# Order of the halo's product, the reciprocals and the rounding of x1 around the output projection

### What does this kernel compute?

```python
mix = sliding_window_attention(x, w_qkv, b_qkv, sinks, w_o)   # window 128, 16 heads of 64, 2 KV heads
x = layer_norm(ALPHA * x + mix, ln1_g, ln1_b)
ple = (p @ ple_w) * sigmoid(x @ ple_gate_w + ple_gate_b)
ffn = conv_ffn(x, w_up, conv_w, conv_b, w_down)               # d_ff 2816, conv over 3 tokens
x = layer_norm(ALPHA * x + ffn + ple, ln2_g, ln2_b)
```

### What does the change do?

On TensorE the halo's product with V comes before pair 7's, and the turn of the halo's output before that of pair 7's reciprocals. ScalarE copies pair 6's reciprocals before the exponentials of the sinks of pair 7, and rounds pair 6's output before the next weight copy. VectorE computes pair 7's reciprocals after pair 6's division and the halo's quotient before pair 6's low part. The projection's first wait asks for six pairs and not seven, and a wait for each of the last two stands inside. In the norm, the last z tile is turned between the second and third matmul of an embedding product; ScalarE scales, shifts and rounds x1 straight from the turned tile, VectorE repeats the scaling in the bank before it subtracts; `ple_out(1, 1)` and the copy of gate weight 3 move behind x1's second block; four dummy matmuls, not five, stand ahead of the first turn of x1.

```diff
--- before.py
+++ after.py
@@ -53,7 +53,7 @@
 ALIGN = 16
 RAW = 6
 SPLIT = 6
-WARM_START, WARM_LN1 = 9, 5
+WARM_START, WARM_LN1 = 9, 4
 ACTS = LATE
 SUMS_FROM = 6
 OUT_PARTS = [(0, 0, HALF), (0, HALF, D), (1, 0, HALF), (1, HALF, HALF + HALF // 2), (1, HALF + HALF // 2, D)]
@@ -203,7 +203,7 @@
         ple_ps, ple_ok = sem("ple_ps"), sem("ple_ok")
         z_ok, z_turned, z_read, ln1_ok, zn_ve, zn_act = sem("z_ok"), sem("z_turned"), sem("z_read"), sem("ln1_ok"), sem("zn_ve"), \
             sem("zn_act")
-        x1_turned, x1_sum, x1_hi, x1_lo = sem("x1_turned"), sem("x1_sum"), sem("x1_hi"), sem("x1_lo")
+        x1_turned, x1_hi, x1_lo = sem("x1_turned"), sem("x1_hi"), sem("x1_lo")
         ln1_var, ln1_rstd, ln2_var, ln2_rstd, hz_var, hz_rstd = (sem("ln1_var"), sem("ln1_rstd"), sem("ln2_var"),
                                                                  sem("ln2_rstd"), sem("hz_var"), sem("hz_rstd"))
         hz_ps, hz_mean, hz_sq, hz_sum, hz_hi, hz_lo = (sem("hz_ps"), sem("hz_mean"), sem("hz_sq"), sem("hz_sum"), sem("hz_hi"),
@@ -323,8 +323,8 @@
                 pe.wait_ge(*low_done(u))
                 w = split[u % SPLIT]
                 for k in range(KT):
-                    if x_ready == o_lo and k == PAIRS - 1:
-                        pe.wait_ge(o_lo, PAIRS)
+                    if x_ready == o_lo and k >= PAIRS - 2:
+                        pe.wait_ge(o_lo, k + 1)
                     last = mm3(o, [blocks(w[i])[:, k, :] for i in range(2)], [x[i](k) for i in range(2)],
                                k == 0, k == KT - 1)
                 last.then_inc(w_used, 1)
@@ -473,7 +473,7 @@
                 pe.wait_ge(h_o, 1)
                 pe.transpose(bank[B_H][:, 0:HR], ho[0:HR, :], ident[0:HR, 0:HR]).then_inc(h_oT, 1)
 
-            def embed(i, b, k):
+            def embed(i, b, k, between=None):
 
                 u = UNIT["p", i]
                 if (b, k) == (0, 0):
@@ -482,8 +482,11 @@
                 if k == 0 and (i, b) != (0, 0):
                     pe.wait_ge(ple_ok, 1 if i == 0 else 2)
                 w = split[u % SPLIT]
-                last = mm3(bank[B_PLE[i][b]][:, :], [ps_[e][:, k, b * P:(b + 1) * P] for e in range(2)],
-                           [w[e][:, k * HALF:(k + 1) * HALF] for e in range(2)], k == 0, k == 1)
+                for n, (a, e) in enumerate(((0, 0), (0, 1), (1, 0))):
+                    last = pe.matmul(bank[B_PLE[i][b]][:, :], ps_[a][:, k, b * P:(b + 1) * P], w[e][:, k * HALF:(k + 1) * HALF],
+                                     start=k == 0 and n == 0, stop=k == 1 and n == 2, skip_group_check=True)
+                    if n == 1 and between is not None:
+                        between()
                 if k == 1:
                     last.then_inc(w_used if b == TB - 1 else ple_ps, 1)
 
@@ -496,7 +499,7 @@
 
                 if n == 0:
                     pe.wait_ge(h_lo, 1)
-                    pe.wait_ge(o_lo, PAIRS - 1)
+                    pe.wait_ge(o_lo, PAIRS - 2)
                 if n == 1:
                     pe.wait_ge(ple_ok, TB)
                 if n >= 2:
@@ -639,18 +642,17 @@
             turn_prob(PAIRS - 1)
             embed(0, 1, 1)
             halo_turn_prob()
+            halo_weigh_v()
             weigh_v(PAIRS - 1)
-            halo_weigh_v()
+            halo_turn_o()
             turn_rden(PAIRS - 1)
-            halo_turn_o()
 
 
             for n in range(KT):
                 project_o(n)
                 if n >= 1:
                     turn_z(n - 1)
-            embed(1, 0, 0)
-            turn_z(KT - 1)
+            embed(1, 0, 0, lambda: turn_z(KT - 1))
             embed(1, 0, 1)
             for k in range(2):
                 embed(1, 1, k)
@@ -784,7 +786,10 @@
                 else:
                     halo_exps()
                     prob_out(PAIRS - 1)
+                    rden_out(PAIRS - 2)
                 exp_sink(j)
+                if j == PAIRS - 1:
+                    o_high(PAIRS - 2)
                 if j + 4 < PAIRS:
                     high("q", j + 4)
                 elif j + 4 == PAIRS:
@@ -796,8 +801,6 @@
                     copy(ps_[0][:, :, :], p_raw[:, :, :]).then_inc(p_hi, 1)
                 if j == PAIRS - 2:
                     ple_out(0, 0)
-            rden_out(PAIRS - 2)
-            o_high(PAIRS - 2)
             sc.wait_ge(h_oT, 1)
             copy(oh[:, :, 0:HALO], bank[B_H][:, 0:HR].rearrange("p (t j) -> p j t", t=HALO)).then_inc(h_hi, 1)
             rden_out(PAIRS - 1)
@@ -821,13 +824,16 @@
 
             normalise_z(0)
             normalise_z(1)
-            ple_out(1, 1)
             for k in range(KT):
-                sc.wait_ge(x1_sum, k + 1)
-                copy(x1h[:, k, HALO:NQ], bank[B_X1[k % 2]][:, 0:TOK]).then_inc(x1_hi, 1)
+                sc.wait_ge(x1_turned, k + 1)
+                sc.activation(x1h[:, k, HALO:NQ], bank[B_X1[k % 2]][:, 0:TOK], ACT.Identity, scale=cols[:, C_G1 + k:C_G1 + k + 1],
+                              bias=cols[:, C_B1 + k:C_B1 + k + 1]).then_inc(x1_hi, 1)
                 if k in (0, 1):
                     normalise_z(k + 2)
-                if k + 3 < KT:
+                if k == 1:
+                    ple_out(1, 1)
+                    high("g", 3)
+                if k >= 1 and k + 3 < KT:
                     high("g", k + 3)
                 if k == KT - 2:
                     sc.wait_ge(hz_sum, 1)
@@ -1001,18 +1007,18 @@
             ve.tensor_copy(hprobT[:, :, :].rearrange("p h r -> p (h r)"), bank[B_H][:, 0:KV * HR])
             ve.tensor_copy(hprobT_first[0:HALO, :, :].rearrange("p h r -> p (h r)"),
                            bank[B_H][0:HALO, KV * HR:2 * KV * HR]).then_inc(h_probT, 1)
-            inverse(PAIRS - 1)
             ve.wait_ge(h_exp, 1)
             ve.tensor_tensor(hden[0:HR, :], hden[0:HR, :], hesink[0:HR, :], ALU.add)
             own()
             ve.reciprocal(hrden[0:HR, :], hden[0:HR, :])
             own()
             divide_o(PAIRS - 2)
-            low_o(PAIRS - 2)
+            inverse(PAIRS - 1)
             ve.wait_ge(h_pv, 1)
             ve.tensor_tensor(ho[0:HR, :].rearrange("r (h d) -> r h d", h=KV),
                              bank[B_H][0:HR, TOK:TOK + KV * HD].rearrange("r (h d) -> r h d", h=KV),
                              hrden[0:HR, :].unsqueeze(2).to_broadcast([HR, KV, HD]), ALU.mult).then_inc(h_o, 1)
+            low_o(PAIRS - 2)
             ve.wait_ge(h_hi, 1)
             ve.tensor_tensor(ol[:, :, 0:HALO], bank[B_H][:, 0:HR].rearrange("p (t j) -> p j t", t=HALO),
                              f32(oh[:, :, 0:HALO]), ALU.subtract).then_inc(h_lo, 1)
@@ -1073,17 +1079,15 @@
             normalise_z(0)
             normalise_z(1)
 
-            def add_x1(k):
-                ve.wait_ge(x1_turned, k + 1)
-                ve.tensor_scalar(bank[B_X1[k % 2]][:, 0:TOK], bank[B_X1[k % 2]][:, 0:TOK], cols[:, C_G1 + k:C_G1 + k + 1],
-                                 cols[:, C_B1 + k:C_B1 + k + 1], ALU.mult, ALU.add).then_inc(x1_sum, 1)
-
             def halo_sum(o):
                 return ve.tensor_reduce(o, bank[B_HALO][:, 0:KT * HALO].rearrange("p (k t) -> p t k", t=HALO),
                                         mybir.AxisListType.X, ALU.add)
 
             def low_x1(k):
                 ve.wait_ge(x1_hi, k + 1)
+                ve.tensor_scalar(bank[B_X1[k % 2]][:, 0:TOK], bank[B_X1[k % 2]][:, 0:TOK], cols[:, C_G1 + k:C_G1 + k + 1],
+                                 cols[:, C_B1 + k:C_B1 + k + 1], ALU.mult, ALU.add)
+                own()
                 ve.tensor_tensor(x1l[:, k, HALO:NQ], bank[B_X1[k % 2]][:, 0:TOK], f32(x1h[:, k, HALO:NQ]),
                                  ALU.subtract).then_inc(x1_lo, 1)
 
@@ -1096,16 +1100,13 @@
                     ve.wait_ge(hz_ps, 2)
                     halo_sum(hvar[:, :]).then_inc(hz_var, 1)
 
-            add_x1(0)
-            add_x1(1)
+            normalise_z(2)
             low_x1(0)
-            normalise_z(2)
+            low_x1(1)
             normalise_z(3)
-            low_x1(1)
             for k in range(KT):
                 halo_ln1(k)
                 if k + 2 < KT:
-                    add_x1(k + 2)
                     low_x1(k + 2)
                 if k in (0, 2, 4):
                     low("g", k + 3)
```

### What does the profiler show before the change?

How to read it: one execution, slowest core, us unless ns; L and a number is a source line. 1 busy time by engine, 2 the same in 40 slices (tenths; PEclk the granted TensorE clock), 3 DMA queues, 4 the chain that set the end, 5 groups by cost and what they waited for, 6 DMA issues and landing times.

```text
span 324.0 us, 5901 instructions; the slowest of 8 cores (322.4 to 324.0 us)
## 1 busy us (share of the span) xinstructions
PE 312.8 (97%) x2231; PEld 286.0 (88%) x2231; DVE 209.5 (65%) x399; ACT 181.8 (56%) x344; POOL 187.8 (58%) x99
## 2 busy tenths in 40 slices
PE   8999999989999999999999999999999999999991
PEld 7888898859998788999999999999999999999981
DVE  2685676665565647366665696697788679634465
ACT  4679778876322626885555555555555555557400
POOL 1005743325551352999996667777776666698800
PEclk9999999997999999999999999999999999999997
DMA  7999823204755097857766545544545656572003
GB/s 187 288 310 318 285 76 120 67 1 126 229 177 186 0 222 260 215 153 197 195 195 209 192 184 169 174 180 172 184 164 190 205 187 197 194 253 73 0 2 130
DMA packets 16764, 55.63 MB, mean 172 GB/s; under 512 B 2256, under 2 KB 2656, under 8 KB 16736
## 3 DMA queue, kind: packets, MB, share of 16 engines
q1 hardware_dynamic: 16736, 55.25, 54.8%
HBM read 54.19 MB, written 1.05 MB: 171 GB/s over the span
## 4 chain that ended last, share of the span: by engine, by line
PE 84%; DMA 4%; ACT 4%; DVE 3%; SPq 3%; issue 1%; DVEq 0%; POOL 0%; ACTq 0%
PE bank L317 26%; PE bank L318 25%; PE bank L319 25%; DMA raw<-w_q 4%; PE bank L390 2%; PE bank L428 2%; PE bank L414 1%; SPq L283 1%; ACT prob L705 1%; DVE prob L913 1%; PE bank L548 1%; PE bank L436 1%; PE bank L512 1%; PE bank L529 1%; SPq L286 0%
## 5 line engine op out<-in xcount | busy, mean ns | idle before, releaser
L853 ACT ACTIVATE tap<-bank,cols 128x256 f32<-128x256 f32 x44 | 24.9, 565 | 67.7 <-PE bank L319 67.7
L1143 DVE SCALAR_TENSOR_TENSOR tap<-bank,cols,tap 128x256 f32<-128x256 f32 x44 | 21.2, 483 | 43.9 <-ACT tap L853 43.4
L1208 POOL TENSOR_TENSOR w1l<-raw,w1h 128x1024 fp32r<-128x1024 f32 x13 | 33.3, 2559 | 25.5 <-ACT w1h L684 25.5
L1208 POOL TENSOR_TENSOR w4l<-raw,w4h 128x1024 fp32r<-128x1024 f32 x13 | 32.3, 2483 | 20.6 <-ACT w4h L684 20.6
L1208 POOL TENSOR_TENSOR w2l<-raw,w2h 128x1024 fp32r<-128x1024 f32 x14 | 40.8, 2911 | 2.8 <-ACT w2h L684 2.8
L1208 POOL TENSOR_TENSOR w5l<-raw,w5h 128x1024 fp32r<-128x1024 f32 x12 | 36.0, 2996 | 3.9 <-ACT w5h L684 3.9
L1208 POOL TENSOR_TENSOR w0l<-raw,w0h 128x1024 fp32r<-128x1024 f32 x5 | 12.8, 2568 | 29.6 <-ACT w0h L684 29.5
L319 PE MATMUL bank<-x1h,w5l 128*128 128x258 f32 x88 | 25.0, 284 | 0.0
L317 PE MATMUL bank<-x1h,w5h 128*128 128x258 f32 x88 | 24.9, 283 | 0.0
L887 DVE TENSOR_TENSOR w0l<-raw,w0h 128x1024 fp32r<-128x1024 f32 x10 | 24.9, 2487 | 0.0
L318 PE MATMUL bank<-x1l,w5h 128*128 128x258 f32 x88 | 24.8, 282 | 0.0
(11 more groups left out here) (365 smaller groups left out, 1080.1 us busy)
## 6 DMA issues: line engine op xcount, KB each, us to landing
raw<-w_up SPq DMA_DIRECT2D x44, 512.0 KB, 5.2
raw<-w_down SPq DMA_DIRECT2D x22, 512.0 KB, 4.3
raw<-w_o SPq DMA_DIRECT2D x8, 512.0 KB, 5.2
raw<-w_gate SPq DMA_DIRECT2D x8, 512.0 KB, 5.3
pre<-first_in SPq DMA_DIRECT2D x8, 392.0 KB, 8.1
raw<-w_q SPq DMA_DIRECT2D x6, 512.0 KB, 13.0
raw<-w_ple SPq DMA_DIRECT2D x2, 512.0 KB, 7.9
g_b<-ln_g SPq DMA_DIRECT2D x2, 512.0 KB, 9.4
```

The lines of the kernel that those rows point to most:

```text
L853: sc.activation(tap[a][:, :], up_bank(kind, f)[:, HALO:NQ], ACT.Identity, scale=cols[:, c + 2:c + 3], bias=cols[:, c + 3:c + 4]).then_inc( ...
L1143: ve.scalar_tensor_tensor(tap[a][:, :], src[:, 1:1 + TOK], cols[:, c + 1:c + 2], tap[a][:, :], ALU.mult, ALU.add)
L1208: gp.tensor_tensor(w[1][:, :], raw[u % RAW][:, :], f32(w[0][:, :]), ALU.subtract).then_inc(w_lo_gp, 1)
```

### How long did it take before?

| | |
|---|---|
| time, median of 3 runs | 325.5 us (325.18 to 325.66) |
| the profiled execution | 325.76 us, span of its slowest core 324.0 us |
| spans of cores 0 to 7 | 322.4, 323.6, 324.0, 322.4, 323.4, 323.6, 323.7, 322.9 us |
| mean granted clock of cores 0 to 7 | 0.994, 0.989, 0.988, 0.997, 0.988, 0.989, 0.988, 0.997 |
| busy: TensorE, VectorE, ScalarE, GpSimd | 97%, 65%, 56%, 58% |
| chain that ended last | TensorE 84%, DMA 4%, ScalarE 4%, VectorE 3% |

### Did it help?

Run time stayed within half a per cent, down by 0.43%.

The changed kernel takes 324.0 us (323.77 to 324.08, five runs) against 325.34 us before (325.06 to 325.66, five runs): ratio 0.9957, 95% interval 0.9942 to 0.9971. That is 1.3 us faster, where 2.2 us were forecast. In the later comparisons some executions had two or more cores at a mean granted clock of 0.91 or lower and took 340 us or more; they are left out of every time, which leaves one of eight executions of the attention half alone and two of thirteen of the norm's half alone, and the rows of the attention half alone are from cores that kept their clock in such an execution.

The account below looks back on a forecast made before the run. TensorE, busy for 97% of the span, was taken to bound the kernel. The terms 0.7 + 1.3 + 0.4 = 2.4 us, less a little for other cores or waits, gave 323.3 us, range 322.4 to 324.8.

Parts of the forecast that it names:

- The main cause is the clock: After attention, most or all cores keep full clock, at 0.6; a further 1.3 us off the slowest core.
- The shorter chain at attention's end: At attention's end, reordered halo work shortens TensorE's waits, some 0.3 us stay idle; projection 0.7 us sooner.
- the moved weight copy on ScalarE: At attention's end, ScalarE has the weight copy behind pair 6's output, so some 0.3 us of TensorE's wait stay idle.
- The step that failed: In the first norm, VectorE's scaling of x1 leaves the way to the gate product; 0.4 us net.
- Both ways in which it is given back: In the norm, the halo mean's bank is freed later, and two weight copies delay x1's third block; within 0.4 net.
- less a little: Over the whole kernel, a small unsized deduction from the 2.4 us because other cores or waits take over.
- The loss of the clock in the gate stage: Gate stage loses the clock for 3 us while the drop after attention stays: about 326.0 us; slower had chance 0.06.

Follow-up runs that it names:

- the attention half alone: Only the diff's pieces up to the projection, none of the norm's, on the kernel before: 324.15 us in its one undisturbed execution.
- the norm's half alone: Only the norm's part of the diff on the kernel before, attention unchanged: ratio 0.9998 (0.9974 to 1.0022), undisturbed executions of 325.48 and 325.73 us.
- the two places: Changed kernel with output weight 2's copy ahead of pair 6's output, embedding's copy and gate weight 3 ahead of the last normalisation: 322.7 us, 0.9909 of the kernel before.

### Why the direction was right and the gain smaller than forecast

**The main cause is the clock, and that step held.** Before, TensorE stood idle for 0.60 and 0.48 us at attention's end, with one short transpose between, and on five of eight cores of the profiled execution the granted clock then fell from 1.00 to 0.50 (2.4 to 1.2 GHz) for some 3 us; the first unit of the output projection took 4.49 us there and 3.00 us on a core that kept the clock. With one wait of 0.33 us left in their place, all eight cores keep it (the wait ahead of the last two products with V grew from 0.29 to 0.36 us). Dummy matmuls in those two waits, with no chain shortened, took the kernel from about 325.7 to 324.3 us (ratio 0.9961, interval 0.9946 to 0.9976); the whole change took it from 325.3 to 324.0. The prediction put 1.3 us on this at a chance of 0.6; a core that had lost the clock gets 1.49 us back. It took its measure from the spans, where it put cores 0, 3 and 7 at 1.6 us before the slowest; that holds for cores 0 and 3, core 7 ended 1.1 us before it. That a gap is just long enough to lose the clock, as it inferred, no run here measured: only waits of 0.60 and 0.48 us, filled ones and the shorter one of 0.33 us were tried.

**The shorter chain at attention's end was sized right, but part of it was lost one step later.** The projection was forecast 0.7 us sooner, and starts 0.74 us sooner, counted from the turn of the halo's probabilities; the wait left ahead of it is 0.33 us where some 0.3 us were forecast. Its second unit then waits for the low part of its own weight, so the way from its first unit to its second takes 3.36 us and not 3.00. The prediction named the moved weight copy on ScalarE only for what it does to TensorE's wait, and did not follow it to GpSimd: weight 2's subtraction starts later there, while VectorE's subtraction of weight 1 comes sooner; the two overlap, and VectorE's takes 1.87 us where it took 1.21. With the copy put back ahead of pair 6's output (the norm's copies were moved in the same kernel) it takes 1.22 us and the stretch 3.02 us. The Trainium skill, "SBUF — State Buffer", section "Who interferes with whom", states that a VectorE instruction with two inputs in SBUF contends with a GpSimd instruction that reads SBUF; this trace agrees, with 0.65 us more for an overlap of 0.79 us than for one of 0.07 us.

**The step that failed is the norm's.** The prediction counted 0.4 us net from scaling x1 on ScalarE straight from the turned tile. The gate product does start sooner, by 0.59 us, counted from the embedding products behind the projection: 0.40 us between the second turned tile and the gate product, and 0.24 us in the shorter stretch of dummy matmuls ahead of the first turned tile, less 0.05 us. But its first block then takes 0.27 us longer and its second 0.29 us, and 0.03 us stay. With the norm's half alone the kernel took 0.9998 of its time before (0.9974 to 1.0022), and the whole way from attention's end to the gate product's fourth block, on a core that lost the clock in both, 45.73 us against 45.75. Both ways in which it is given back had been named, and both were undersized. ScalarE stands idle for 1.44 us ahead of the last normalisation, since VectorE's part of it comes behind two scalings and two subtractions, and the copy that frees the bank of the halo's mean stands behind it, which delays the second block. And two weight copies of 1.06 us delay x1's third block to 107.26 us, so that its low part, started at 108.49 us and 0.43 us long, is ready at 108.92 us, 0.14 us before the gate product's third block starts at 109.06. With the embedding's copy and one weight copy moved into the idle 1.44 us, these two stretches fell to 3.23 and 3.00 us.

The rounding itself became dearer, too: 0.56 us for ScalarE's operation with scale and bias from a column each, against 0.38 for the plain copy. The Trainium skill, "ScalarE: Activation LUTs", section "What ACT_TABLE_LOAD costs", gives about 93 ns for each such pointer operand; the trace agrees, with 0.18 us for two.

**The sum.** Forecast: 0.7 + 1.3 + 0.4 us, less a little, which made 2.2 us. Read from the stretches of a core that had lost the clock: 0.74 + 1.49 - 0.36 + 0.03, less a few hundredths over the rest, 1.86 us up to the gate product's fourth block, of which some 0.15 us are lost again behind it. Measured: 1.3 us, interval 0.9 to 1.9. What remains between the two is within the interval, and its cause is not shown. Two things bear on it: the cores reach attention's end up to 0.7 us apart, and the time goes by the slowest alone; and in the later comparisons the kernel before took 325.5 to 325.9 us, in the median 0.3 us more than in this one.

So the 2.2 us were missed by the norm's 0.4 us, which did not come, and by the 0.36 us lost in the projection's first unit, which the forecast did not have; a clock worth 1.49 and not 1.3 us made up for a part.

The loss of the clock in the gate stage, named as the strongest way to end slower, did not come: the dummy matmul left out took 0.23 us off TensorE's list, and there the clock stayed at full on all eight cores.

### What carries over to other kernels?

Where cores of one program differ in span, look at their granted clock in stretches: the same short waits can cost one core 1.5 us and another nothing, and the slowest sets the time. Filling such a wait with dummy matmuls tells in one run whether the clock or the chain is worth shortening. When a small operation moves ahead of a weight copy, follow that copy through the next engine and on to the unit that uses it, and put copies that nobody waits for where their engine stands idle: here the two places were worth as much again as the whole change.

### What was not expected of the hardware?

The clock is lost after idle times of only 0.60 and 0.48 us, with one of 0.29 us some 2.3 us ahead of them, and not on every core: on the same instructions and the same waits cores 0, 3 and 7 stayed at 1.00 in one execution, while the other five ran for some 3 us at 0.50, on core 2 from some 0.2 us after the projection had begun. In the kernel with the norm's half alone it fell again on six of eight, on core 2 only some 1.1 us after that point. What decides between two cores with the same waits stays open; no run here varied it.
